# First layer's scores: the second pass contracts 64 rows alone, in pairs on the array's halves

## The edit

For all tiles but the sample tile, the high passes of both maps are issued first, where map 0's scores stood; the low passes of both maps follow where map 1's stood. A low pass reads only the 64 rows that hold the low query and the high key: rows 0 to 63 for map 0, rows 64 to 127 for map 1. Its matmuls alternate between the maps, chunk by chunk, into different banks. `s_done` is raised by the last matmul of either map.

```diff
+            def high_scores(m):
+                t = tile_of(m)
+                pe.wait_ge(qk_lo, m + 1)
+                pe.wait_ge(q_doubled, m + 1)
+                if m == 0:
+                    pe.wait_ge(masks_ready, 1)
+                wait(pe, exp_done, 2 * m)
+                for mp in range(2):
+                    for bank, k0, n in role.score_chunks(t, 2 * mp):
+                        pe.matmul(sc[:, bank, 0:n], qh[:, mp, :], km[:, mp, k0:k0 + n], start=True, stop=False)
+
+            def low_scores(m):
+                pairs = list(zip(role.score_chunks(tile_of(m), 0), role.score_chunks(tile_of(m), 2)))
+                for i, pair in enumerate(pairs):
+                    for mp, (bank, k0, n) in enumerate(pair):
+                        own = halves[mp][0]
+                        last = pe.matmul(sc[:, bank, 0:n], ql[own, mp, :], km[own, mp, k0:k0 + n], start=False, stop=True)
+                        if i == len(pairs) - 1:
+                            last.then_inc(s_done, 1)
...
                 if old:
                     turn_a(c - 2, 0)
-                if mid:
+                if mid and tile_of(c - 1) != SAMPLE:
+                    high_scores(c - 1)
+                elif mid:
                     scores(c - 1, 0)
                 if old and tile_of(c - 2) != SAMPLE:
                     turn_a(c - 2, 1)
                 if proj and cut < KC:
                     project(c, range(cut, KC))
                 if mid and tile_of(c - 1) != SAMPLE:
-                    scores(c - 1, 1)
+                    low_scores(c - 1)
```

## The program it belongs to

```python
h = _rmsnorm(x, norm_a[l])
q, k, v, g = jnp.split(h @ w_in_a[l], [...], axis=-1)
q = _rope(q.reshape(b, s, 2 * A_HEADS, A_HEAD_DIM), pos)      # A_HEAD_DIM = 64
k = _rope(k.reshape(b, s, 2 * A_HEADS, A_HEAD_DIM), pos)
s = jnp.einsum('bqhd,bkhd->bhqk', q, k) * (A_HEAD_DIM ** -0.5)
p = _masked_softmax(s, q_pos, k_pos).reshape(b, A_HEADS, 2, sq, -1)
a = p[:, :, 0] - lam * p[:, :, 1]
return jnp.einsum('bhqk,bkhe->bqhe', a.astype(v.dtype), v)
```

## The kernel as it stood

| | before |
|---|---|
| median of 3 runs | 783.34 us (782.46 to 802.22) |
| profiled execution | 781.05 us; span of the page 777.7 us |
| span of cores 0 to 7 | 626.8, 671.6, 777.7, 776.3, 772.7, 778.0, 772.0, 778.3 us |
| TensorE busy | 704.3 us (91%) |
| VectorE busy | 404.4 us (52%) |
| ScalarE busy | 372.4 us (48%) |
| GpSimd busy | 204.4 us (26%) |
| first pass of the scores, L685, 128 matmuls | 45.8 us busy |
| second pass of the scores, L690, 128 matmuls | 41.2 us busy |

### Profiler output for the unedited kernel

One profiled execution on the slowest core, in us unless ns is written; L12 is line 12 of the kernel. 1 busy time (PEld: TensorE's weight loads), 2 busy tenths in 40 slices (PEclk: granted clock), 3 DMA queues, 4 the chain that ended last, 5 costly groups with the idle time before them and its releaser, 6 DMA issues. The chain is left out here.

```text
span 777.7 us, 11011 instructions; the slowest of 8 cores (626.8 to 778.3 us)
## 1 busy us (share of the span) xinstructions
PE 704.3 (91%) x3538; PEld 571.9 (74%) x3538; DVE 404.4 (52%) x1005; ACT 372.4 (48%) x1072; POOL 204.4 (26%) x422
## 2 busy tenths in 40 slices
PE   3789999999999999999997799982899989999894
PEld 3568888887888878888776688872545578889773
DVE  3587686776867768677675443331113243322221
ACT  4576666676665766657565422220212244443410
POOL 0354444444444444444441111110210100000000
PEclk9999999999999999999998989996899999999987
DMA  7722121121211212111142731109500021111021
GB/s 212 257 89 76 49 75 52 43 70 48 75 52 50 63 48 76 51 58 55 48 117 65 227 110 55 50 32 325 224 2 0 1 54 42 41 41 41 1 82 58
DMA packets 48497, 60.58 MB, mean 78 GB/s; under 512 B 6064, under 2 KB 30512, under 8 KB 48432
## 3 DMA queue, kind: packets, MB, share of 16 engines
q1 hardware_dynamic: 48144, 59.28, 24.3%
q10 hardware_dynamic: 288, 0.52, 0.2%
HBM read 52.12 MB, written 7.67 MB: 77 GB/s over the span
## 5 line engine op out<-in xcount | busy, mean ns | idle before, releaser
L111 PE MATMUL core_a_pj<-core_wide_h,core_a_store 128*128 128x512 f32 x432 | 180.5, 418 | 12.0 <-DVE core_wide_l L1200 11.9
L113 PE MATMUL core_a_pj<-core_wide_h,core_a_store 128*128 128x512 f32 x432 | 172.3, 399 | 0.0
L112 PE MATMUL core_a_pj<-core_wide_l,core_a_store 128*128 128x512 f32 x432 | 172.0, 398 | 0.0
L111 PEld LDWEIGHTS core_a_pj<-core_wide_h,core_a_store 128*128 128x128 f32 x432 | 82.5, 191 | 26.9 <-issue 11.9
L113 PEld LDWEIGHTS core_a_pj<-core_wide_h,core_a_store 128*128 128x128 f32 x432 | 82.4, 191 | 19.6
L1126 ACT ACTIVATE core_a_p<-core_a_sc,core_a_nmax 128x128 f32<-128x128 f32 (+5 forms) x96 | 61.0, 635 | 73.1 <-DVE core_a_nmax L1385 70.8
L112 PEld LDWEIGHTS core_a_pj<-core_wide_l,core_a_store 128*128 128x128 f32 x432 | 82.8, 192 | 15.0
L1492 POOL TENSOR_TENSOR core_a_roped<-core_a_xcos,core_a_xsin 128x128 f32<-128x128 f32 x96 | 69.3, 741 | 41.9 <-DVE core_a_xsin L1434 41.9
L1385 DVE TENSOR_REDUCE core_a_nmax<-core_a_sc 128x1 f32<-128x128 f32 (+5 forms) x96 | 60.0, 625 | 3.3
L1200 DVE SCALAR_TENSOR_TENSOR core_wide_l<-raw,first_gains,core_wide_h 128x512 fp32r<-128x512 f32 x64 | 49.0, 790 | 9.0 <-ACT core_wide_h L976 9.0
L1112 ACT ACTIVATE core_a_aT<-core_a_tr 128x512 f32<-128x512 f32 (+2 forms) x64 | 28.9, 452 | 51.4 <-PE core_a_tr L706 51.4
(11 more groups left out here) (190 smaller groups left out, 1400.3 us busy)
## 6 DMA issues: line engine op xcount, KB each, us to landing
raw<-in_w_in_a SPq DMA_DIRECT2D x62, 256.0 KB, 2.8
raw<-in_w_out_a SPq DMA_DIRECT2D x16, 256.0 KB, 3.0
core_own_w<-in_w_b SPq DMA_DIRECT2D x16, 256.0 KB, 10.0
raw<-in_w_out_b SPq DMA_DIRECT2D x16, 256.0 KB, 2.6
core_oin<-in_x SPq DMA_DIRECT2D x6, 512.0 KB, 7.3
scratch_o<-core_a_og SPq DMA_DIRECT2D x48, 64.0 KB, 1.5
core_oin<-scratch_o SPq DMA_DIRECT2D x6, 512.0 KB, 4.9
core_a_p<-in_x SPq DMA_DIRECT2D x6, 512.0 KB, 3.9
```

Source lines behind the costliest of these rows:

```text
L111: pe.matmul(out, stat[0], mov[0], start=first, stop=False)
L112: pe.matmul(out, stat[0], mov[1], start=False, stop=False)
L113: return pe.matmul(out, stat[1], mov[0], start=False, stop=last)
```

## Forecast, written ahead of the run

The prediction took TensorE, 91% busy, to bound the first layer's steps, with VectorE's loop nearly as long. Long steps cancel out and the others give 4 to 5 us: 783.3 - 4.5 = 778.8 us, range 772 to 787.

## Measured

The kernel now needs 0.55% more time.

The changed kernel took 788.18 us (median of 16 runs; 784.62 to 875.86) against 784.44 us for the kernel before in the same runs. The ratio is 1.0055, 95% interval 1.0035 to 1.0075: slower by about half a per cent. In some executions of either kernel the cores of one die show a lower granted clock and take longer (the 875.86 us is one of these); the ratio leaves them out.

What follows compares the result with a forecast made beforehand.

Steps and rivals of the forecast that it cites:

- the two halves would run at once: Second pass on TensorE: the 64-row matmuls of both maps overlap fully; called an estimate, from column groups at 0.03 us each.
- 8 us on the core of tiles 4 and 5: Second pass of that core: 128 matmuls, about 16 us scaled by columns; with full overlap 8 us go.
- case for the other side: Halves don't overlap or shape change costs a drain, first map still waits: 5 to 10 us more; slower by over 2%: 0.04.
- matmuls of four column groups at 0.03 us each: Evidence for full overlap on TensorE: on column groups, 48 matmuls of 128 columns took 1.49 us, 0.03 each.
- the short steps had slack: Steps other than those of tiles 4 and 5: shorter rows, more slack, give about half of the single-chunk passes, 4 to 5 us.
- the 4.5 us to be gained there: The whole gain subtracted in the forecast's sum: 783.3 - 4.5 = 778.8 us.
- the first map's later scores: Steps of tiles 4 and 5: maximum, exponential and difference start 0.3 us later, cancelling the 0.35 us saved.
- the loop through VectorE is nearly as long as TensorE's: First layer's steps, core of tiles 4 and 5: TensorE is 91% busy, but VectorE's loop is nearly as long.
- a gap of 0.16 us before a weight load: TensorE's load starts at 363.01 us, after VectorE's last low piece of queries and keys ends at 362.93.
- core 7, with more second-pass matmuls: The core of tile 7 has 192 second-pass matmuls, saves about 16 us and stops setting the end.

## Review

### Why the prediction was wrong

The cause of the slower time: each step now goes from matmuls of 128 rows to matmuls of 64 rows and back (a visit), and at either change the weight load, which otherwise runs under the matmul ahead, starts only when that matmul is nearly done, so that a visit costs about 0.4 us. The pair saves one matmul per chunk, 0.23 us at 512 columns and 0.15 at 320. With the same order of work and all 128 rows kept, the kernel's time was that of before (ratio 1.0008, interval 0.9978 to 1.0038) and its steps were as before to 0.03 us; with 64 rows and the old order, where a step makes two or four such visits, it took 847.04 us against 782.44. The change itself measured 788.18 us, ratio 1.0055 (1.0035 to 1.0075).

Point by point:

- **That the two halves would run at once.** Right: the two matmuls of a pair start 3 ns apart, and in tile 7's step on core 7 the low passes took 0.67 us of TensorE's issue time instead of 0.93.
- **That overlap would therefore save up to half of the second pass, 8 us on the core of tiles 4 and 5.** Wrong, and the step that failed first. The sum had no term for going in and out of the shape; the prediction named a drain only in its case for the other side. That term, read from the starts of successive matmuls, is 0.17 us on a turn or 0.10 us on a score matmul ahead of the pair, about 0.20 us on the pairs themselves, and 0.10 us on the first matmul behind them. For tile 3: 0.10 + 0.20 + 0.10 - 0.23 saved = +0.17 us, and the step grew by 0.18. For tile 7: 0.17 + 0.20 + 0.10 - 2 x 0.23, and 0.08 less because a score matmul behind a turn had cost 0.08 more and there is one such place fewer, gives -0.07; the step shrank by 0.08. The evidence it leaned on, matmuls of four column groups at 0.03 us each, came from runs of 24 and 48 in a row; it priced the inside of a run and not its two ends.
- **That the short steps had slack and so would give half of their second pass, 4 to 5 us, and those of tiles 4 and 5 little.** Wrong, and this was the whole of the forecast gain. With the whole second pass left out, tile 3's step was 7.716 us against 7.718 on core 7, and the whole kernel gained 1.0% (0.9903, interval 0.9874 to 0.9933), where a sum of issue times gives 16 us of 783. On the core of tiles 4 and 5 the four short steps then gave 0.23 us per head together and the step of tile 5 alone gave 0.60: the reverse of what was forecast. In short steps TensorE waits for ScalarE's copy of the turned weights before it can multiply the values; the scores fill that wait. Slack in the other engines was read as room for a gain, where the question was what TensorE itself would wait for next. So the change could only add: in place of the 4.5 us to be gained there, the steps of tiles 0 to 3 cost that core 4.3 us in eight heads, and those of tiles 4 and 5, put at nothing, cost 1.3.
- **That in the long steps the first map's later scores would cost 0.3 us and cancel the gain.** The delay came, and larger than forecast: VectorE waited 0.62 us for these scores in the changed kernel, and 0.53 us with the new order and all 128 rows. Its cost did not: with the new order alone the step kept its 9.067 us, because VectorE then waited 0.47 us for the next projection instead of 0.80, and no longer 0.23 us for ScalarE.
- **That the loop through VectorE is nearly as long as TensorE's, read from a gap of 0.16 us before a weight load.** Misread. In the kernel before, that load had a gap of 0.14 to 0.20 us in the step of tile 5 of each of the first seven heads on that core, so it does wait for VectorE's last piece. But the matmul behind the load started 0.23 to 0.24 us after the one ahead of it, as matmuls of 512 columns do without any wait. The gap was idle time of the weight load, which TensorE did not pay for.
- **That core 7, with more second-pass matmuls, would save about 16 us and stop setting the end.** Wrong: even with the whole second pass left out it came down by only 18 us, from 778.3 to 760.4. With the change it makes eight visits per head and lost 5.2 us by the sum of its step lengths, where core 2, with six, lost 5.6. With 783.3 and 784.4 us both came to within 2.4 us of the slowest, core 4, which has core 7's work.
- **The time.** 778.8 us with 772 to 787 was forecast, 788.18 measured. The case named for the other side, 790 us, had a drain at the change of shape in it, and joined it to halves that don't overlap and to a late first map; of these only the drain cost time (the late map was real but free), so that its figure lies near the measured one is partly luck.

The Trainium skill, page "TensorEngine Tiling (Array Packing)", section Tiling Modes (Key Properties), says that changing the tiling mode, and not merely the tile, drains TensorE. This case's traces agree, and give its price: at 512 columns a weight load is held back 0.24 to 0.36 us at a change of shape and starts about 0.07 us before the modelled end of the matmul ahead, and a visit costs about 0.4 us. The Trainium skill, page "TensorE: Matmul & The Clock Gate", Part 3 (Measured speedup vs the span model), reckons the span of a pack as the time of one matmul and about 4 ns for each further one. This case's trace agrees: the two matmuls of a pair start 3 ns apart in the median, and at most 13.

### What to carry to other kernels

Price a packed group of small matmuls as one visit: what its run saves, less a fixed cost at its two ends. Here that cost is 0.4 us, so a visit has to save about two matmuls of 448 columns to pay (such steps shrank by 0.01 us, and those with two of 512 by 0.08). Gather as many pairs as possible in one visit. Before counting a shorter matmul as a gain, ask what TensorE waits for right behind it; where a copy by another engine ends last, the matmuls only fill the wait. A test that leaves the whole piece out prices this in one run.

### What the runs showed of the hardware

- A weight load for a matmul of 64 rows did not start until a matmul of 128 rows ahead of it was nearly done (some 0.07 us before its modelled end), nor the other way round. At 512 columns, with 64 rows in the old order, the load waited 0.24 to 0.25 us at each change, and starts lay 0.43 us apart instead of 0.23.
- One change, from 64 rows back to 128, adds 0.19 to 0.21 us between the starts, from 256 to 512 columns.
- Between the pairs of one visit, on the same two halves, nothing of the kind was paid: two pairs of 512 columns (behind a turn) took 0.67 us to the next matmul, where one pair (behind a score matmul) took 0.43, so the second added 0.24 us.
- An idle time before a weight load need not delay its matmul: with the load held back 0.14 to 0.20 us, the matmul still started 0.23 to 0.24 us after the one ahead.
